# Inverse transform of a long convolution: mirrored sums and differences in time-major form, then transposes

**Trace summary.** How to read it: one execution, slowest core, us unless ns; L and a number is a source line. 1 busy time by engine, 2 the same in 40 slices (tenths; PEclk the granted TensorE clock), 3 DMA queues, 4 the chain that set the end, 5 groups by cost and what they waited for, 6 DMA issues and landing times.

```text
span 2662.0 us, 32000 instructions
## 1 busy us (share of the span) xinstructions
PE 2619.7 (98%) x12705; PEld 2192.0 (82%) x12705; DVE 1837.4 (69%) x1917; ACT 1291.8 (49%) x1567; POOL 38.0 (1%) x63
## 2 busy tenths in 40 slices
PE   6989999999999999999999999999999999999999
PEld 3679988888888888888888888888888888988887
DVE  6978788888886644577776867765554665666565
ACT  3345444444344444555555544444444565545463
POOL 0000000000000000000000000000000000000000
PEclk9999999999999999999999999999999999999999
DMA  9988778888878855565555655555565556634554
GB/s 345 373 316 332 269 255 294 302 300 314 296 251 280 283 183 183 195 207 198 192 190 190 200 180 190 190 190 190 195 199 197 182 184 172 184 113 159 198 179 142
DMA packets 295725, 598.49 MB, mean 225 GB/s; under 512 B 21769, under 2 KB 46996, under 8 KB 285348
## 3 DMA queue, kind: packets, MB, share of 16 engines
q1 hardware_dynamic: 285952, 561.56, 62.4%
q0 software_dynamic: 5632, 25.76, 2.9%
q10 hardware_dynamic: 4004, 9.28, 0.9%
HBM read 586.07 MB, written 10.49 MB: 224 GB/s over the span
## 4 chain that ended last, share of the span: by engine, by line
PE 95%; DVE 3%; DMA 1%; ACT 1%; issue 0%; ACTq 0%; SPq 0%; DVEq 0%
PE ps L895 27%; PE ps L897 27%; PE ps L896 27%; PE ps L1018 2%; PE ps L1002 2%; PE ps L1005 2%; PE ps L1004 2%; PE ps L1088 1%; DMA raw<-in_w_ada 1%; DVE w_lo L2259 1%; DVE ada_acc L2287 1%; PE ps L1431 1%; PE ps L1433 1%; PE ps L1432 1%; DVE group_acc L2391 0%
## 5 line engine op out<-in xcount | busy, mean ns | idle before, releaser
L2259 DVE TENSOR_TENSOR w_lo<-raw,w_hi 128x1024 fp32r<-128x1024 f32 x870 | 1051.0, 1221 | 693.3 <-ACT w_hi L1577 691.5
L1577 ACT CAST w_hi<-raw 128x1024 fp32r<-128x1024 f32 x870 | 908.5, 1051 | 1089.1 <-PE ps L897 962.8
L895 PE MATMUL ps<-w_lo,x_hi 128*128 128x512 f32 x2592 | 1022.1, 394 | 7.5 <-DVE x_lo L2406 4.2
L897 PE MATMUL ps<-w_hi,x_lo 128*128 128x512 f32 x2592 | 1012.4, 391 | 0.0
L896 PE MATMUL ps<-w_hi,x_hi 128*128 128x512 f32 x2592 | 1011.8, 390 | 0.0
L895 PEld LDWEIGHTS ps<-w_lo,x_hi 128*128 128x128 f32 x2592 | 489.0, 189 | 112.2 <-DVE x_lo L2406 6.5
L897 PEld LDWEIGHTS ps<-w_hi,x_lo 128*128 128x128 f32 x2592 | 488.5, 188 | 103.0
L896 PEld LDWEIGHTS ps<-w_hi,x_hi 128*128 128x128 f32 x2592 | 489.2, 189 | 101.0 <-issue 1.7
L2287 DVE SCALAR_TENSOR_TENSOR ada_acc<-raw,cond,ada_acc 128x2048 f32<-128x2048 f32 x64 | 150.1, 2345 | 2.1 <-DMA raw<-in_w_ada 1.1
L895 PE MATMUL ps<-w_lo,pooled_hi 128*128 128x512 f32 x384 | 150.2, 391 | 0.0
L897 PE MATMUL ps<-w_hi,pooled_lo 128*128 128x512 f32 x384 | 149.5, 389 | 0.0
(11 more groups left out here) (403 smaller groups left out, 2205.5 us busy)
## 6 DMA issues: line engine op xcount, KB each, us to landing
raw<-in_w_m SPq DMA_DIRECT2D x128, 1024.0 KB, 5.1
raw<-in_w_in SPq DMA_DIRECT2D x72, 1024.0 KB, 6.4
raw<-in_w_ada SPq DMA_DIRECT2D x64, 1024.0 KB, 5.1
raw<-in_pool_w_in SPq DMA_DIRECT2D x64, 1024.0 KB, 5.2
raw<-in_w_ada SPq DMA_DIRECT2D x64, 512.0 KB, 6.8
raw<-in_pool_w_out SPq DMA_DIRECT2D x32, 1024.0 KB, 5.1
raw<-in_ple_w_gate SPq DMA_DIRECT2D x32, 1024.0 KB, 5.1
raw<-in_mla_w_in SPq DMA_DIRECT2D x24, 1024.0 KB, 5.1
```

The lines of the kernel that those rows point to most:

```text
L895: mm(bank, xh, wl, start=start, stop=False)
L897: ins = mm(bank, xl, wh, start=False, stop=stop)
L1577: nc.scalar.copy(by_ktile(st, w_hi[st.half_slot(j, half)][:, 0:n]), raw_half(st, j, half)).then_inc(hi_split, 1)
L2259: tt(by_ktile(st, w_lo[slot][:, 0:n]), raw_half(st, j, half), by_ktile(st, w_hi[slot][:, 0:n].bitcast(F32)), ALU.subtract).then_inc(lo_spl ...
```

**Timings so far.**

| what | value |
|---|---|
| median of three runs | 2661.95 us (2661.59 to 2662.98) |
| the profiled execution's own time | 2663.37 us |
| its span | 2662.0 us |
| TensorE matmul busy (PE) | 2619.7 us, 98% |
| VectorE busy (DVE) | 1837.4 us, 69% |
| ScalarE busy (ACT) | 1291.8 us, 49% |
| chain that ended last | PE 95%, DVE 3%, DMA 1%, ACT 1% |

**Reference program.**

```python
def fft_long_conv(u, k_spec, skip):
    y = irfft(rfft(u, n=2 * L, axis=1) * k_spec[None], n=2 * L, axis=1)[:, :L]
    return y + u * skip

def hyena(z, ...):                       # z: 256 tokens x 3 * 1024 channels
    v, x1, x2 = split(short_conv(z, conv_w, conv_b), 3, axis=-1)
    y = v
    for n, gate in enumerate((x1, x2)):
        k_spec = two_sided_spectrum(filt[:, 0, n], filt[:, 1, n])
        y = gate * fft_long_conv(y, k_spec, skip[n])
    return y
```

**Patch.** The sums and differences of the products of a frequency and its mirror are formed on VectorE (`sum_and_difference`). The inverse then needs only the 128 lower frequencies for the even tokens and as many for the odd ones. It has the table as the stationary operand, and gives tokens on the partitions; ScalarE copies the result to `y_tm`, and eight transposes behind the first half of the next chunk (`turn_back`) bring it to channels on the partitions. `regate` reads and writes even and odd tokens apart. The sum and difference of the imaginary part stand behind the seventh weight half of the second chunk (hook 15). One "a" unit moves from the end of a round's second chunk to its first chunk.

```diff
-    dft = np.stack(forward + [tab.T[freqs] / S for tab in (cos_tf, -sin_tf)])
+    dft = np.stack(forward + [tab.T[freqs][:, tokens] / S for tab in (cos_tf, -sin_tf)])
...
-    ... ("in_g", 4, [("wwa", "wwaa"), ("ww", "wwa")]),
+    ... ("in_g", 4, [("wwaa", "wwaa"), ("ww", "ww")]),
...
         def inverse(n):
             pe.wait_ge(hy_split, 2 * n + 2)
+            for t in range(2):
+                bank, tokens = ps[:, 4 + t, :], slice(t * P, (t + 1) * P)
+                for m in range(2):
+                    part = 1 - t if m else t
+                    mm(bank, dft_lo[:, 2 + m, 0, tokens], prod_hi[m][:, part, :], start=m == 0, stop=False)
+                    mm(bank, dft_hi[:, 2 + m, 0, tokens], prod_hi[m][:, part, :], start=False, stop=False)
+                    ins = mm(bank, dft_hi[:, 2 + m, 0, tokens], prod_lo[m][:, part, :], start=False, stop=m == 1)
+            ins.then_inc(inv_mm, 1)
+
+        def turn_back(n):
+            pe.wait_ge(inv_kept, n + 1)
             for ct in range(4):
-                part = slice(ct * P, (ct + 1) * P)
-                bank = ps[:, 4 + ct // 2, ct % 2 * S:(ct % 2 + 1) * S]
-                for m in range(2):
-                    for f in range(2):
-                        mm(bank, prod_hi[m][:, f, part], dft_lo[:, 2 + m, f, :], start=m + f == 0, stop=False)
-                        mm(bank, prod_hi[m][:, f, part], dft_hi[:, 2 + m, f, :], start=False, stop=False)
-                        ins = mm(bank, prod_lo[m][:, f, part], dft_hi[:, 2 + m, f, :], start=False, stop=m + f == 2)
+                for t in range(2):
+                    ins = nc.tensor.transpose(ps[:, 4 + ct // 2, (2 * (ct % 2) + t) * P:(2 * (ct % 2) + t + 1) * P],
+                                              y_tm[:, t, ct * P:(ct + 1) * P], ident[:])
             ins.then_inc(fm_full if n % 2 else hy_i, 1)
...
+        def inverse_copy(n):                    # ScalarE, ahead of gate() in the next chunk
+            act.wait_ge(inv_mm, n + 1)
+            nc.scalar.copy(y_tm[:], ps[:, 4:6, :]).then_inc(inv_kept, 1)
...
+        def sum_and_difference(low, high, done):            # VectorE
+
+            then(tt(low, low, high, ALU.add))
+            stt(out=high, in0=high, scalar=-2.0, in1=low, op0=ALU.mult, op1=ALU.add).then_inc(done, 1)
...
-            tt(prod_re[:], prod_re[:], hy_tmp[:], ALU.subtract).then_inc(hy_prod, 1)
+            then(tt(prod_re[:], prod_re[:], hy_tmp[:], ALU.subtract))
+            sum_and_difference(prod_re[:, 0], prod_re[:, 1], hy_prod)
...
+        def combine_im(n):
+            dve.wait_ge(hy_prod, 2 * n + 2)
+            sum_and_difference(spec[:, 2], spec[:, 3], hy_sum)
...
-                y, col = hy[b][:, 0, ct], COL["skip"] + 8 * o + 4 * b + ct
-                ins = stt(out=y, in0=y, scalar=fm_b[:, col:col + 1], in1=ps[:, 4 + ct // 2, ct % 2 * S:(ct % 2 + 1) * S],
-                          op0=ALU.mult, op1=ALU.add)
+                y, col = hy[b][:, 0, ct].rearrange("p (s t) -> p t s", t=2), COL["skip"] + 8 * o + 4 * b + ct
+                conv = ps[:, 4 + ct // 2, ct % 2 * S:(ct % 2 + 1) * S].rearrange("p (t s) -> p t s", t=2)
+                ins = stt(out=y, in0=y, scalar=fm_b[:, col:col + 1], in1=conv, op0=ALU.mult, op1=ALU.add)
...
-                           15: lambda: yb_rest(0) if i == 2 else None, 16: lambda: products_rest(i)},
+                           15: lambda: (yb_rest(0) if i == 2 else None, combine_im(i)), 16: lambda: products_rest(i)},
```

More of the change, by code:

```diff
@@ L82 @@
     ("first", 1, [("aaaaaawaa", "")] + [("aawaawaawaa", "")] * 2 + [("aawaawawaaaw", "www")]),
-    ("in_vu", 1, [("wa", "waaa")]), ("in_h", 2, A2), ("in_h2", 1, A2), ("in_g", 4, [("wwa", "wwaa"), ("ww", "wwa")]),
+    ("in_vu", 1, [("wa", "waaa")]), ("in_h", 2, A2), ("in_h2", 1, A2), ("in_g", 4, [("wwaa", "wwaa"), ("ww", "ww")]),
     ("mix", 1, [("ww", "a")] * 8), ("w_o", 1, [("ww", "wawa")] * 4),
@@ L239, in block_kernel @@
     prod_re = at("prod_re", 144, [2, CH])
+    y_tm = at("y_tm", 144, [2, CH])
     gate_out = [at("gate_out0", 184, [2, CH]), at("gate_out1", 176, [2, CH])]
@@ L426, in block_kernel @@
     hy_prod = sem("hy_prod")
+    inv_mm = sem("inv_mm")
+    hy_sum = sem("hy_sum")
+    inv_kept = sem("inv_kept")
     hy_i = sem("hy_i")
@@ L909, in pair, with chunk @@
             return lambda c, t: ps[:, 2 * m + t, :]
-        def chunk(st, i, c, m, m_static, hi, lo, kts=KT, middle=None):
+        def chunk(st, i, c, m, m_static, hi, lo, kts=KT, middle=None, early=None):
             j = sum(len(f + r) for f, r in st.chunks[:c])
@@ L921, in chunk @@
                         kt += 2
+                        if early and kt == 2:
+                            early()
                     if middle and kt == KT // 2:
@@ L1241, in _ @@
             chunk(st, n // 2, n % 2, 10 + n, n, x_hi, x_lo,
-                  middle=(lambda n=n: turn_signal(n // 2)) if n % 2 == 0 else None)
+                  middle=(lambda n=n: turn_signal(n // 2)) if n % 2 == 0 else None,
+                  early=(lambda n=n: turn_back(n // 2 - 1)) if n % 2 == 0 and n else None)
             if n % 2 == 0:
@@ L1254, in _ @@
         for i in range(4):
-            chunk(st, 0, 2 * i, i * 2 + 18, 0, ya_hi, ya_lo, W1 // P)
+            chunk(st, 0, 2 * i, i * 2 + 18, 0, ya_hi, ya_lo, W1 // P, early=None if i else lambda: turn_back(3))
             if i == 0:
@@ L1842, in in_g @@
                     nc.scalar.copy(hy_odd[:], ps[:, 5:8:2, :]).then_inc(odd_copied, 1)
+                else:
+                    inverse_copy(i - 1)
                 gate(n - 1)
@@ L1854, in round_products @@
             for m in range(2):
-                act.wait_ge(hy_prod, 2 * n + 2)
+                if m:
+                    act.wait_ge(hy_sum, n + 1)
+                else:
+                    act.wait_ge(hy_prod, 2 * n + 2)
                 nc.scalar.copy(prod_hi[m][:], prod_re[:] if m == 0 else spec[:, 2:4]).then_inc(hy_round, 1)
@@ L1871, in mix_hook @@
             if c == 0:
+                inverse_copy(3)
                 gate(7)
-            if c == 0:
                 yb_round(1)
```

**Estimate beforehand.** TensorE was taken to bound the kernel where the change acts. 2.05 us less a round, 8.2 us in four, less 0.5 us idling gave about 7.7 us: 2654.3 us, in 2652.8 to 2657.5 us.

**Effect.**

| | kernel before | changed kernel |
|---|---|---|
| median, 20 runs each | 2663.03 us | 2658.28 us |
| span of the profiled execution | 2662.0 us | 2658.8 us |
| first forward transform to first transpose of `mixed` | 236.77 us | 232.29 us |

The account below looks back on a forecast made before the run.

Parts of the forecast that it names:

- That TensorE bounds the stage, and what the inverse saves: In a round of in_g TensorE is busy all 52.00 us; 5.76 us removed, 2.76 and 0.95 added, 2.05 less.
- The copy to `y_tm` hides under the first half of the next chunk: After the inverse, ScalarE's copy of about 1 us hides under the first weight half, 12 matmuls of 0.23 us.
- VectorE's additional work has to be ready for `prod_lo` only: four sums of 2.8 us against an addition of 2.26 us taken away, net 0.5 us, within a slack of 1.4 us in most rounds: Between forward transform and inverse, VectorE gains at most 2.8 us, loses 2.26; prod_lo at most 0.5 us later, mostly absorbed.
- The third round idles 0.3 to 0.5 us more: In the third round of in_g, TensorE, already waiting 0.2 us for prod_lo, should idle 0.3 to 0.5 us more.
- At most 1 us a round lost where the regate waits for the transposes: In the next chunk, regate waits behind an extra ada_acc and transposes; almost nothing lost, at most 1 us a round.
- The rival, VectorE behind by over 2.5 us in each round: VectorE, with 2.8 us more work, late on w_lo and gated signal: about 2664 us; chance of over 0.2% slower 0.03.

**Why the gain was 4.75 us and not 7.7 us.**

The main cause: the sums and differences on VectorE delay the rests of the streamed weights of the same round, so that TensorE waits for half 14 or 15 of the weights in three of the four rounds. That costs 3.7 us of the 8.6 us (4 x 2.16 us) that the shorter inverse frees. With the sums left out, and nothing else changed, the stretch from the first forward transform to the first transpose of `mixed` falls from 232.29 to 228.58 us, and TensorE waits in none of the four rounds. With the same sums moved behind the last weight half, every wait for weights in the second chunks of the rounds is gone, and the stretch is 231.02 us. So 1.27 us of the 3.71 us hang on the place of the sums; the other 2.44 us stay there, most of them in the third round, where TensorE then waits 1.5 us for `prod_lo`, the rest of the products that the inverse needs. A smaller cause is a wait in the stage `mix`, which costs 0.92 us. The sum closes: 8.64 us freed and 0.46 us by which the third round of the kernel before exceeds its second, less 3.71 and 0.92 us, is 4.47 us, and the stretch fell by 4.48 us.

- **That TensorE bounds the stage, and what the inverse saves.** Right. 48 products of 256 columns gave way to 12 of 512 columns and eight transposes: 3.51 us in place of 5.76 us by the trace. The forecast for the new operations was 3.71 us. In the round without a wait, the distance from one forward transform to the next fell from 53.03 to 50.87 us, 2.16 us where 2.05 was forecast.
- **The copy to `y_tm` hides under the first half of the next chunk.** Right: TensorE never waits for it.
- **VectorE's additional work has to be ready for `prod_lo` only: four sums of 2.8 us against an addition of 2.26 us taken away, net 0.5 us, within a slack of 1.4 us in most rounds.** This is the step that failed. The two amounts were set against each other as if they stood ahead of the same deadline. Between the forward transform and the inverse VectorE also has to deliver the rests of weight halves 12 to 15, each with its turn on TensorE 2.72 us after the last. The sums of the real part stand ahead of half 14, those of the imaginary part ahead of half 15; the addition taken away stood behind both. Half 14 became 1.47 us later in the first round, where only about 0.5 us was free, and TensorE stood 1.17 us. The four rounds lost 1.17, 0.02, 1.98 and 0.53 us against a round without a wait. The net size was right, since `prod_lo` starts 0.53 us later in the first round, but the slack of 1.4 us was there in the second and fourth round only: in the kernel before, the last `prod_lo` ended 24.19, 23.07, 24.79 and 23.07 us behind the forward transform, and the inverse's turn is at 24.48 us. That TensorE never waited for `prod_lo` is luck in part: in the first and third round it came at 24.71 and 25.82 us, after that turn, and the weights had made TensorE later still. With the "a" unit put back in its old place it waited for it in all four rounds, and the stretch was 237.74 us.
- **The third round idles 0.3 to 0.5 us more.** Too small. It also has `yb_rest`, 1.13 us from start to start, in front of half 15 as well, and waits twice, for 0.81 us and 0.55 us by the trace; its distance from forward transform to inverse grew by 1.62 us.
- **At most 1 us a round lost where the regate waits for the transposes.** Right for the rounds: no wait of TensorE falls in a first chunk. In the stage `mix`, behind the last round, there is one, which the forecast did not place. The distance from the start of the last inverse to the first transpose of `mixed` fell by 1.24 us, where 2.16 us were freed; the wait costs the other 0.92 us. The wait is the same with the sums left out (0.7 us by the profile), so it is not theirs.
- **The rival, VectorE behind by over 2.5 us in each round.** The kernel did not end slower, though the engine that this rival names was the right one. VectorE has time left in the whole: its busy time in the round without a wait is 48.07 of 50.87 us.

The wait in `mix` is read from VectorE's timeline of the changed kernel, behind the last inverse, which ends at 551.74 us:

```profile
555.53 1.66 DVE L2668 SCALAR_TENSOR_TENSOR hy<-hy,fm_b,ps 128x256 f32<-128x256 f32 x4 [1.76 <-PE ps L1248]
557.22 1.23 DVE L2674 TENSOR_TENSOR hy<-hy 128x1024 f32<-128x1024 f32 x1
559.57 1.23 DVE L2679 TENSOR_TENSOR hy_r<-hy,hy_r 128x1024 fp32r<-128x1024 f32 x1 [1.12 <-ACT hy_r L1884]
560.71 2.35 DVE L2310 SCALAR_TENSOR_TENSOR ada_acc<-raw,cond,ada_acc 128x2048 f32<-128x2048 f32 x1
562.97 3.49 DVE L2282 TENSOR_TENSOR w_lo<-raw,w_hi 128x1024 fp32r<-128x1024 f32 x3
```

The regate now begins 3.79 us behind the inverse, since it waits for the transposes, where it began 0.20 us behind it before (556.95 us, with the inverse ending at 556.75 us). The next `w_lo` starts 11.23 us behind the inverse instead of 7.64 us, and TensorE's fifth half finds it late. No run took this chain apart, so it is a reading of the trace and not shown by an experiment.

Late loads of weights cost the four rounds nothing alone, but they take part in the third and fourth round. ScalarE's waits for `raw` of the stage `in_g` rose from 4.1 to 22.2 us. With the sums left out they are still 17.3 us, and TensorE waits in none of the four rounds. With the sums in place, the chain that ended last, from 460 to 495 us, runs through one of these loads and on to half 14 of the third round, at 489.96 us (start us, us, what):

```profile
461.81 9.03 DMA raw<-in_w_in
...
470.86 1.06 ACT w_hi L1591
...
474.23 1.23 DVE gate_out L2515
...
489.96 1.14 DVE w_lo L2282
```

VectorE's first operation on the spectrum (`hy_re`) started 3.97 us behind the forward transform in every round of the kernel before, but 4.22 and 4.53 us behind it in the third and fourth round of the changed one, and half 14 then came 1.96 us later than without the sums, not 1.47 us. In the fourth round that decides: half 14 ended 19.37 us behind the forward transform, its turn is at 19.04 us, and 0.51 us earlier it would have been in time. With the "a" unit back in its old place, and the sums where they were, VectorE began at 3.97 us again and TensorE did not wait for weights in the fourth round; the new gap ahead of `prod_lo` cost more than that gave. That the late start holds about 0.5 us in each of these two rounds is an estimate from these rows, as no run took the late loads away alone.

In both traces VectorE takes its operations in program order, so that an operation put ahead delays all behind it: half 14 starts only behind `multiply_im`, at 386.99 us in the first round, though ScalarE began to round its `w_hi` at 379.36 us. The Trainium skill, "Perfetto Trace Analysis", section "Tensor Engine Instruction (MATMUL, LD_WEIGHTS)", calls VectorE a strict first-in, first-out engine, and the trace agrees.

**What to carry to other kernels.**

When work is added to an engine that feeds the bottleneck engine several things in turn, write down the deadline of each item it delivers, in its program order, and compare each with its own turn. Work taken away behind an item doesn't pay for work added ahead of it, even when both lie in the same stretch and the engine's total is under its limit. And read what is free in every round, not in a typical one: in the kernel before, half 14 of the weights had 0.5, 1.6, 1.1 and 1.6 us in the four rounds, and `prod_lo` 0.3, 1.4, none and 1.4 us. The sums put 1.47 us ahead of the first, so the first and the third round had to wait by these rows alone, and the fourth did once late loads had taken another 0.5 us.

**What the runs showed of the hardware.**

A wait of TensorE costs more than the profile lists for it. The first one is listed as 0.83 us, and the round is 1.17 us longer. A product is shown 0.39 us long while the next starts 0.23 us later, so 0.16 us of the pause is hidden in the modelled end of the last one; and the first product behind the pause starts the next only 0.34 us later instead of 0.23 us. The two terms make 0.27 of the 0.34 us, and most of the rest is that the next ten products start 0.224 to 0.240 us apart instead of 0.227 us. Over the five waits, 3.1 us are listed, and 3.71 + 0.92 = 4.63 us were lost. The Trainium skill, "Perfetto Trace Analysis", section "Tensor Engine Instruction (MATMUL, LD_WEIGHTS)", says that the end of a matmul is estimated from its size and a delay of SBUF and not observed, which agrees with the first of the two terms. Losses on TensorE are therefore better measured from start to start.
